# Masked scores ahead of the last sample sum, a group norm by Ln and Exp, and the dt product inside the opening transposes

## The diff under test

In six of the eight groups (`CHAINED`) VectorE makes the masked scores and the weight split of group g + 1 ahead of the last sample sum of group g, and the z evacuation between the two halves of the gate. ScalarE squares y after it has evacuated B, C and the state. TensorE sums the squares after the first projection unit of the next group. The group norm's factor is Exp(-0.5 Ln(.)) on ScalarE; the reciprocal on VectorE is gone. At the start, the dt weights are loaded by ScalarE's queue and split first, and the dt product is done tile by tile between the transposes of x.

```diff
+CHAINED = (1, 2, 3, 4, 6, 7)
@@ TensorE
+            def dt_tile(k):
+                if k == 0:
+                    pe.wait_ge(w_hi_done, 1)
+                    pe.wait_ge(w_lo_done, 1)
+                pe.wait_ge(h_hi_ready, k + 1)
+                pe.wait_ge(h_lo_ready, k + 1)
+                for n, (w, x) in enumerate(((w_hi, h_hi), (w_hi, h_lo), (w_lo, h_hi))):
+                    for b, (t0, tn) in enumerate(EVEN):
+                        mm = pe.matmul(ps[:, b, 0:tn], w[:, J_DT, k, 0:P], x[:, k, t0:t0 + tn],
+                                       start=(k == 0 and n == 0), stop=(k == KT - 1 and n == 2))
+                return mm
...
                 mm.then_inc(xt_done, 1)
+                if m > 1:
+                    dt_tile(m - 2)
...
+            dt_tile(KT - 2)
+            dt_tile(KT - 1).then_inc(unit_done, 1)
...
-                rms(g - 1)
                 if nxt < GROUPS:
                     gu(nxt, 0)
+                rms(g - 1)
...
-            unit(Pair(J_DT), 1, h_hi, h_lo, k_ready=h_ready(0))
@@ ScalarE
+            act_e.wait_ge(w_cleared, 1)
+            act_e.dma_start(w32[:, 0, :, 0:HEADS], w_block(w_in, 0, DI + CONVD, HEADS)).then_inc(w_landed[0], 16)
...
+            split_w(Pair(J_DT))
...
-                nc.scalar.activation(halves(ssum[:, :]), ps[:, 6:8, 0:TH], ACT.Sqrt, bias=eps[:, 0:1], scale=1.0 / 256)\
-                  .then_inc(yroot_done, 1)
+                nc.scalar.activation(halves(ssum[:, :]), ps[:, 6:8, 0:TH], ACT.Ln, bias=eps[:, 0:1], scale=1.0 / 256)\
+                  .then_inc(yln_done, 1)
+                act_e.wait_ge(yln_done, g + 1)
+                nc.scalar.activation(ssum[:, :], ssum[:, :], ACT.Exp, scale=-0.5).then_inc(yroot_done, 1)
...
-                y_squares(g - 1)
                 cst(g)
...
                 state_evac(g - 1)
+                y_squares(g - 1)
@@ VectorE
                 dve.wait_ge(yroot_done, g + 1)
-                nc.vector.reciprocal(ssum[:, :], ssum[:, :]).then_inc(yr_done, 1)
-                dve.wait_ge(yr_done, g + 1)
...
                 for i in range(2):
+                    if i and g + 1 in CHAINED:
+                        evac_unit(g + 1, 4)
                     nc.vector.scalar_tensor_tensor(out=work[:, i, TP:T], in0=act[:, g % 2, 2 + i, S0:CONV_N:TAPS],
...
-                split_w(Pair(group_pair(g, 2) + 1))
-                evac_unit(g, 4)
+                if g not in CHAINED:
+                    split_w(Pair(group_pair(g, 2) + 1))
+                    evac_unit(g, 4)
+                    masked_scores(g)
...
                 combine_prompt(g)
                 if more:
                     conv(nxt, 3)
+                if nxt in CHAINED:
+                    masked_scores(nxt)
+                    split_w(Pair(group_pair(nxt, 2) + 1))
                 sample(g, 3)
                 combine(g)
```

More of the change, by code:

```diff
@@ L456, in hybrid_step @@
         yroot_done = sem("yroot_done")
-        yr_done = sem("yr_done")
+        yln_done = sem("yln_done")
         ynorm_done = sem("ynorm_done")
@@ L605, in _ @@
                 sp.dma_start(xtok[:, c, :], x_prompt[0, c * P:(c + 1) * P, :]).then_inc(x_landed, 16)
-            sp.wait_ge(w_cleared, 1)
-            sp.dma_start(w32[:, 0, :, 0:HEADS], w_block(w_in, 0, DI + CONVD, HEADS)).then_inc(w_landed[0], 16)
             for g in range(GROUPS):
@@ L1167, in _ @@
                 make_h(0, m, G_MIX, x_prologue, 0)
-            split_w(Pair(J_DT))
             split_w(Pair(1))
@@ L1564, in _ @@
         def _(pool):
+            nc.gpsimd.memset(w32[:, 0, :, HEADS:P], 0.0).then_inc(w_cleared, 1)
             nc.gpsimd.memset(ident[:, :], 1.0).then_inc(ident_ready, 1)
@@ L1571, in _ @@
                                     pattern=[[1, P]], channel_multiplier=-1).then_inc(ident_ready, 1)
-            nc.gpsimd.memset(w32[:, 0, :, HEADS:P], 0.0).then_inc(w_cleared, 1)
             nc.gpsimd.memset(ones[:, :], 1.0).then_inc(const_ready, 1)
@@ L1968, in combine @@
                                                    op0=ALU.mult, op1=ALU.add).then_inc(cchain, 1)
-                for i in range(2):
                     dve.wait_ge(cchain, n + i + 1)
@@ L1973, in combine, with masked_scores @@
                       .then_inc(comb_done, 1)
-            def window(g):
-                nxt = g + 1
-                more = nxt < GROUPS
-                split_w(Pair(group_pair(g, 2) + 1))
-                evac_unit(g, 4)
+            def masked_scores(g):
                 dve.wait_ge(cb_done, g + 1)
@@ L1987, in window @@
                   .then_inc(cbm_done, 1)
+            def window(g):
+                nxt = g + 1
+                more = nxt < GROUPS
+                if g not in CHAINED:
+                    split_w(Pair(group_pair(g, 2) + 1))
+                    evac_unit(g, 4)
+                    masked_scores(g)
                 if due(4 * g):
```

## What the kernel has to compute

```python
proj = h @ w_in                      # z, x, B, C and dt
dt = softplus(dt_raw + dt_bias)
conv = silu(causal_depthwise_conv(x, B, C))
cb = einsum('bcqgn,bcsgn->bcgqs', Cc, Bc)
y_diag = einsum('bcgrqs,bcsgrp->bcqgrp', cb[:, :, :, None] * decay, xdt)   # decay is causal
y = y_diag + y_off + xs * d_skip     # samples: state * exp(dt A) + dt x B, then summed with C
y = y * silu(z)
yg = y.reshape(b, l, 8, 256)         # 8 groups
yg = yg * rsqrt(mean(yg * yg, axis=-1, keepdims=True) + 1e-5)
out = (yg.reshape(b, l, 2048) * norm_g) @ w_out
```

## The kernel as it stood

| what | before |
|---|---|
| time, median of 3 | 1606.86 us (1602.57 to 1607.55) |
| profiled execution, its span | 1605.78 us, 1604.0 us |
| TensorE matmul busy | 1517.1 us (95%) |
| VectorE / ScalarE / GpSimd busy | 1161.5 / 687.1 / 584.4 us |
| mean granted TensorE clock | 0.98 of full speed |
| TensorE busy in 220 to 260 us | 35.83 of 40 us, granted clock 0.91 |
| masked scores (L1985), one | 0.68 us |
| reciprocal of the group norm (L1875), one | 3.40 us |
| group norm root (L1239), one; a table load of ScalarE | 0.69 us; 1.28 us |

### Profiler output for the unedited kernel

How to read it: one execution, slowest core, us unless ns; L and a number is a source line. 1 busy time by engine, 2 the same in 40 slices (tenths; PEclk the granted TensorE clock), 3 DMA queues, 4 the chain that set the end, 5 groups by cost and what they waited for, 6 DMA issues and landing times.

```text
span 1604.0 us, 30561 instructions
## 1 busy us (share of the span) xinstructions
PE 1517.1 (95%) x12329; PEld 1494.3 (93%) x12329; DVE 1161.5 (72%) x1533; ACT 687.1 (43%) x1043; POOL 584.4 (36%) x573
## 2 busy tenths in 40 slices
PE   5899889889897999999999999999999999999996
PEld 5899889889896899999999999999999999999996
DVE  4688898864888889789797443464454897979943
ACT  3765765525555343434343333432234343434321
POOL 3077766732776422323273122100001141414701
PEclk9999999999998999999999999999999999999998
DMA  5455455433454322414233232222222223232411
GB/s 168 103 150 155 144 168 150 146 110 116 149 158 136 116 73 80 132 54 138 74 106 105 85 127 80 79 80 80 80 83 87 96 85 115 80 118 79 132 54 54
DMA packets 158932, 173.44 MB, mean 108 GB/s; under 512 B 13913, under 2 KB 146897, under 8 KB 158785
## 3 DMA queue, kind: packets, MB, share of 16 engines
q1 hardware_dynamic: 137032, 131.30, 26.2%
q0 software_dynamic: 9472, 26.50, 5.3%
q10 hardware_dynamic: 12288, 13.71, 3.0%
HBM read 159.53 MB, written 12.21 MB: 107 GB/s over the span
## 4 chain that ended last, share of the span: by engine, by line
PE 63%; DVE 1%; issue 1%; ACT 1%; POOL 0%; ACTq 0%; DVEq 0%
PE ps L941 28%; PE ps L662 17%; PE ps L966 15%; PE ps L1048 1%; PE ps L682 1%; DVE rstd L1806 0%; PE ps L1016 0%; DVE w_lo L2118 0%; PE ps L919 0%; PE ps L705 0%; PE ps L770 0%; POOL ssum L1595 0%; ACT arena L1539 0%; ACT w_hi L1434 0%; PE ps L1040 0%
## 5 line engine op out<-in xcount | busy, mean ns | idle before, releaser
L662 PE MATMUL ps<-h_hi,w_hi 128*128 128x260 f32 (+2 forms) x1296 | 272.8, 292 | 9.3 <-issue 4.7
L662 PE MATMUL ps<-h_hi,w_lo 128*128 128x260 f32 (+2 forms) x1296 | 263.3, 285 | 0.0
L662 PE MATMUL ps<-h_lo,w_hi 128*128 128x260 f32 (+2 forms) x1296 | 263.2, 285 | 0.0
L1434 ACT ACTIVATE w_hi<-w 128x512 fp32r<-128x512 f32 x232 | 138.2, 626 | 242.0 <-PE ps L941 163.4
L662 PEld LDWEIGHTS ps<-h_hi,w_hi 128*128 128x128 f32 x1296 | 204.5, 192 | 12.8 <-issue 10.3
L941 PE MATMUL ps<-h_hi,w_hi 128*128 128x260 f32 x1024 | 207.3, 284 | 4.6 <-DVE work L2150 4.5
L941 PE MATMUL ps<-h_hi,w_lo 128*128 128x260 f32 x1024 | 207.1, 284 | 0.0
L941 PE MATMUL ps<-h_lo,w_hi 128*128 128x260 f32 x1024 | 206.6, 283 | 0.0
L2118 DVE TENSOR_TENSOR w_lo<-w,w_hi 128x512 fp32r<-128x512 f32 x232 | 187.0, 832 | 25.3 <-ACT w_hi L1434 24.8
L662 PEld LDWEIGHTS ps<-h_hi,w_lo 128*128 128x128 f32 x1296 | 203.0, 191 | 0.0
L662 PEld LDWEIGHTS ps<-h_lo,w_hi 128*128 128x128 f32 x1296 | 202.9, 191 | 0.0
(11 more groups left out here) (259 smaller groups left out, 3599.2 us busy)
## 6 DMA issues: line engine op xcount, KB each, us to landing
w<-in_mlp_w_up SPq DMA_DIRECT2D x32, 1024.0 KB, 5.4
w<-in_mlp_w_down SPq DMA_DIRECT2D x32, 1024.0 KB, 5.1
w<-in_ssd_w_in SPq DMA_DIRECT2D x16, 1024.0 KB, 5.8
w<-in_cm_w_in SPq DMA_DIRECT2D x16, 1024.0 KB, 5.4
w<-in_ssd_w_in SPq DMA_DIRECT2D x16, 512.0 KB, 5.4
arena<-in_state_ssm POOLq DMA_DIRECT2D x64, 128.0 KB, 3.5
arena<-scr_a ACTq DMA_DIRECT2D x16, 512.0 KB, 3.6
arena<-scr_bc POOLq DMA_DIRECT2D x32, 256.0 KB, 3.9
```

What stands on the lines that cost most here:

```text
L662: mm = pe.matmul(ps[:, 2 * slot + b, 0:tn], w[:, pair.w_slot, k, col:col + P], x[:, k, t0:t0 + tn], start=(k == 0 and n == 0), stop=(k == ...
L1434: nc.scalar.activation(blocks(w_hi)[:, (p.ring + n) % 8], src, ACT.Copy)\
```

## On the chip

Change in run time: +0.33%.

The changed kernel takes 1612.28 us (median of 10 runs, 1607.44 to 1615.68) where the kernel before takes 1606.3 us (10 runs, 1602.57 to 1610.37): a ratio of 1.0033, interval 1.0023 to 1.0044. It is slower by about 6 us.

What follows compares the result with a forecast made beforehand. TensorE was taken to set the end, and a cycle through GpSimd each window's length. From 1606.9 us, +17.5 in the groups, -7.5 in the prologue and -1.5 behind the last group gave +8.5, about 1615 us, range 1598 to 1624.

Steps and rivals of the forecast that it cites:

- That the masked scores' stalls on TensorE do not set a window's length: First mixer's group windows: TensorE's six stalls for masked scores, 23.6 us in all, lie off the cycle setting a window's length.
- That work moved behind y_diag lengthens this half of the cycle: Ends of groups: scores, weight split and z evacuation cost about 3.6 us at 0, 1, 2, less at 3, 5, 6; +17.5 us.
- That the stretch ahead of y_diag keeps its length: Group windows, sum of squares to y_diag: GpSimd's chain decides when y_diag starts; no gain or loss was entered here.
- a sooner GpSimd chain as the way to 1580 us: Group windows, strongest way to be wrong: GpSimd's chain starts or runs sooner, six stalls vanish, about 1580 us; faster overall 0.22.
- That removing the reciprocal gives nothing inside a window: Group windows: the 3.40 us reciprocal lies ahead of y_diag, where VectorE waits anyway, so removing it gives nothing.
- The prologue: Kernel start: dt product moves into idle TensorE time, first projections start near 31 instead of 38.70 us; about -7.5 us.
- The last group: Behind the last group, TensorE waiting for normalised y: missing reciprocal less one more table load and the Exp gives -1.5 us.

## Looking back

### Why the prediction was right, and where its sum was not

The prediction said slower, 1615 us, and the kernel takes 1612.28. The main cause is the new order inside the groups. With the order alone put back the changed kernel takes 1602.09 us, 0.9974 of the time before, against 1.0033 with it: the order costs 0.59%, about 9.5 us, and the new prologue, which alone brings 1603.79 us (0.9978), hides about 3.5 us of that.

About half of these 9.5 us is what the prediction named, and half is not. With TensorE's sum of the squares of y alone put back ahead of the next group's first projection unit the kernel takes 1607.65 us (1.0005): that move costs 0.28%, about 4.5 us, and the prediction gave it no term. The other 0.31%, about 5 us, lies with what VectorE and ScalarE do in another order, less what the stretch ahead of y_diag gives back; of that only the weight split was timed alone (1607.7 us, 1.0011). That the squares come later on ScalarE cost nothing that shows: in group 2 they start 0.04 us after the VectorE result that they read, as before. So the closeness of 1615 to 1612.28 is in part luck: a prologue taken too large and a move that was not priced stand against a stretch that gave back 8.6 us.

In each group window the sum of squares starts the group norm; GpSimd makes its state products and then the low half of the normalised y; VectorE's y_diag, which adds TensorE's product inside a chunk to y, waits for that; then come VectorE's sample sums and the gate, and the squares of the next sum.

- *That the masked scores' stalls on TensorE do not set a window's length* was right. With the order back TensorE stalls 25.8 us for the scores, and the kernel is faster than before; with the sum of squares back ahead of the projections TensorE stalls 34.5 us for that sum, and the kernel is 4.5 us faster than the changed one. A window's length is set by the cycle from one sum of squares to the next, as told above, and TensorE has slack in it.

- *That work moved behind y_diag lengthens this half of the cycle* was right, and its size in sum. The prediction took 3.6 us for a group in which VectorE comes last and less where the last sample sum had waited for GpSimd, 17.5 us in all. Between y_diag and the next sum the traces show +3.87, +3.41, +2.95, +2.84 and +2.53 us in groups 1, 2, 3, 5 and 6. At the sum of group 0 the changed kernel stands at 127.13 us and the same kernel with the old order at 124.39: 2.74 us there, 18.34 together. Group by group it was less good: group 3 was taken as 1.4 us and gave 2.95. With the 2.2 us weight split moved there and nothing else, the stretch grew by 1.45 to 2.27 us in those five groups.

- *That the stretch ahead of y_diag keeps its length*, for which the sum had no term, is the step that failed. It gave back 1.91, 1.76, 2.74 and 2.20 us in groups 1, 2, 3 and 6, 8.6 us together. With the weight split gone from beside it, GpSimd's sum of squares takes 1.29 instead of 2.59 us and the wait for its store of B and C 1.9 instead of 3.8 us; with nothing but the split moved the sum takes 1.28 us, the wait 2.20, and the stretch of group 2 falls from 20.22 to 18.30 us. With scores and z evacuation early but the split put back beside the sum both are long again (2.58 and 3.82 us) and the stretch is 3.2 to 4.5 us longer than with it early; that kernel took 1614.42 us (1.0052). The prediction named a sooner GpSimd chain as the way to 1580 us; it came, but it only shortened one half of the cycle while the other half grew by more.

- *That removing the reciprocal gives nothing inside a window* was right, but it was not free either. In group 2 VectorE starts the normalised y 1.5 us sooner after the sum of squares, but ScalarE, with three table loads of 1.28 us instead of two, starts its high half of y 1.2 us later after it, and GpSimd's low half needs that. With root and reciprocal back the kernel takes 1608.44 us (1.0011), 0.22% less; with the old order the norm makes no measurable difference (0.9974 with Ln and Exp, 0.9978 without).

- *What was not foreseen*: in group 5, the first after the half output product, the sum on TensorE now stands behind a projection unit, Ln waits 3.55 us for it, and y_diag starts 3.85 us later than with that move undone. With the move undone alone the kernel takes 1607.65 us, 0.28% less.

- *The prologue* was taken as -7.5 us and gave -4.62 at the first projections and about -3.5 in the time; with the prologue alone 2.25 us of the lead are left at the sum of group 0. The second weight split ended at 33.26 us (30.97 + 2.29), not near 31: VectorE's last low half of h ended at 29.64 us (27.12 before), and ScalarE's high half of those weights, which the split needs, at 30.94.

- *The last group* was taken as -1.5 us for the norm. From the last sum of squares to the end the changed kernel needs 1060.84 us against 1061.91, 1.07 less; but with root and reciprocal back it is 1060.85, so this is not the norm's.

The Trainium skill says in "Advanced Engine Details and Errata", section "GPSIMD Details", that GpSimd shares a read and a write interface with VectorE and conflicts with VectorE instructions that have two SBUF inputs. The weight split has two SBUF inputs, and the traces agree for the sum of squares: 2.58 or 2.59 us beside the split, 1.28 or 1.29 us away from it. Before, in group 2, the split ends at 233.73 us and the sum at 234.87; with scores and z evacuation early but the split put back, 183.64 and 184.77: as if the sum stood still until the split was done. The store's longer wait has, by the traces, another cause. The end of the split lets SyncE issue the next weight load of 1024 KB, and where the store falls into that load (388 GB/s in the 1.5 us behind its issue, in group 2 before) it waits 3.79 us, where it comes after it (96 GB/s in the changed kernel) 1.88; no run moved the load without the split.

### What to carry to other kernels

Look for the cycle that repeats from window to window, and follow it across engines, before counting the busiest engine's stalls: here 25 to 34 us of TensorE's waits did not set the end, and a 2.2 us VectorE instruction that was moved from one half of the cycle to the other lengthened the one by about 2 us per window and shortened the other by nearly as much. When an instruction is moved, ask also whom it stood beside and which transfer its end sets off: beside the weight split a GpSimd sum took 2.59 instead of 1.29 us, and the weight load behind the split came with a store's wait of 3.8 instead of 1.9 us. Parts of a change are best timed one by one; here a prologue worth 3.5 us was hidden by an order that cost more.

### What the runs showed of the hardware that was not expected

GpSimd's 128 x 520 sum took 2.58 to 2.59 us beside a VectorE weight split of 128 x 2048 and 1.28 to 1.29 us without it; a 128 x 256 state product took 2.54 us beside a split and 0.95 us without. GpSimd's wait for its small store to land was 3.8 to 3.9 us in the orders in which the store falls into a 1024 KB weight load and 1.9 to 2.2 us in the others (group 2 of the kernels above). Exp after Ln took a table load of its own, 1.28 us, each time.
